# The gate stage opens with the third pair's products on the first block, and VectorE forms every sum there

**Trace summary.** One profiled execution on the slowest core, in us unless ns is written; L12 is line 12 of the kernel. 1 busy time (PEld: TensorE's weight loads), 2 busy tenths in 40 slices (PEclk: granted clock), 3 DMA queues, 4 the chain that ended last, 5 costly groups with the idle time before them and its releaser, 6 DMA issues.

```text
span 2892.2 us, 40124 instructions
## 1 busy us (share of the span) xinstructions
PE 2838.6 (98%) x14954; PEld 2337.1 (81%) x14954; DVE 1975.5 (68%) x3350; ACT 1327.4 (46%) x2386; POOL 156.2 (5%) x138
## 2 busy tenths in 40 slices
...
GB/s 289 159 143 106 127 176 117 189 105 98 158 67 119 102 109 95 93 281 182 135 117 115 116 107 127 146 102 128 111 123 138 77 95 90 103 110 132 294 135 103
DMA packets 144930, 384.58 MB, mean 133 GB/s; under 512 B 39008, under 2 KB 39264, under 8 KB 135776
## 3 DMA queue, kind: packets, MB, share of 16 engines
...
...
## 4 chain that ended last, share of the span: by engine, by line
PE 86%; DVE 7%; ACT 2%; DVEq 2%; DMA 1%; issue 1%; SPq 1%; POOL 0%
PE gb L2365 26%; PE mb L2409 22%; PE gb L2409 19%; PE gb L2783 5%; PE gb L2395 4%; PE mb L2627 2%; PE mb L2600 1%; PE mb L2622 1%; PE mb L2528 1%; DVE tmp_c L1997 1%; DVE inv_c L2000 1%; ACT sc L1306 1%; DVE w_lo L1551 1%; PE mb L2693 1%; DMA lc_u<-scratch_u 1%
## 5 line engine op out<-in xcount | busy, mean ns | idle before, releaser
L2365 PE MATMUL gb<-h_hi,w_hi 128*128 128x512 f32 x1024 | 408.5, 399 | 3.3 <-DVE w_lo L1551 2.9
L2365 PE MATMUL gb<-h_lo,w_hi 128*128 128x512 f32 x1024 | 406.6, 397 | 0.0
L2365 PE MATMUL gb<-h_hi,w_lo 128*128 128x512 f32 x1024 | 406.2, 397 | 0.0
L1551 DVE TENSOR_TENSOR w_lo<-w_raw,w_hi 128x1024 fp32r<-128x1024 f32 x216 | 262.9, 1220 | 79.6 <-ACT w_hi L1027 78.6
L1027 ACT ACTIVATE w_hi<-w_raw 128x1024 fp32r<-128x1024 f32 x216 | 227.9, 1055 | 87.4 <-PE gb L2783 40.7
L2365 PEld LDWEIGHTS gb<-h_hi,w_hi 128*128 128x128 f32 x1024 | 193.1, 189 | 51.8 <-issue 6.5
L2365 PEld LDWEIGHTS gb<-h_lo,w_hi 128*128 128x128 f32 x1024 | 193.1, 189 | 42.8 <-issue 5.1
L2365 PEld LDWEIGHTS gb<-h_hi,w_lo 128*128 128x128 f32 x1024 | 193.1, 189 | 40.2
L2409 PE MATMUL mb<-t_hi,fw_hi 128*128 128x512 f32 x528 | 208.1, 394 | 12.0 <-DVE t_lo L1723 9.9
L2409 PE MATMUL mb<-t_hi,fw_lo 128*128 128x512 f32 x528 | 207.1, 392 | 0.0
L2409 PE MATMUL mb<-t_lo,fw_hi 128*128 128x512 f32 x528 | 207.0, 392 | 0.0
...
## 6 DMA issues: line engine op xcount, KB each, us to landing
w_raw<-in_wstream SPq DMA_DIRECT2D x216, 512.0 KB, 3.6
...
td_raw<-scratch_hid SPq DMA_DIRECT2D x154, 256.0 KB, 3.1
w_raw<-in_wgate SPq DMA_DIRECT2D x66, 512.0 KB, 7.1
...
raw_last<-in_wgate SPq DMA_DIRECT2D x22, 512.0 KB, 3.6
...
```

The costliest lines, as they stand in the source:

```text
L1551: dve.tensor_tensor(w_lo[s][:, :], w_raw[s][:, :], w_hi[s][:, :].bitcast(fp32), ALU.subtract).then_inc(w_ready.sem, 1)
L2365: last = pe.matmul(bank(j), w, r, start=(i == 0), stop=(i == n - 1))
```

**Old kernel.**

- median of three runs: 2892.95 us
- the profiled execution: 2893.9 us, its span 2892.2 us
- TensorE busy: 2838.6 us, 98% of the span
- VectorE, ScalarE, GpSimd busy: 1975.5, 1327.4, 156.2 us
- mean granted TensorE clock: 0.992 of 2.4 GHz

**Task.**

```python
x = x + gate1 * token_mixers(h, ...)
h = modulate(rms_norm(x, norm2_g), shift2, scale2)
x = x + gate2 * swiglu(h, w_gate_up, w_down)

def swiglu(h, w_gate_up, w_down):
    gate, up = split(h @ w_gate_up, 2)     # 1024 -> 2 * 2816
    return (silu(gate) * up) @ w_down
```

**Change tried.** The first two products of pair 2 move from steps 14 and 15 to steps 4 and 5, ahead of all five places. For this the gate tile of pair 2 is loaded first into the buffer of pair 0's up tile, the up tile follows once step 5's weights are split, and pair 2's gate tile is loaded a second time later. Products 1, 4, 6 and 7 now have three banks in turn (6, 7, 5) instead of two. The sums c11 of pairs 0 and 1 move to another place in memory and are formed right after the t1 tiles. `first_sums` goes, and VectorE does its fourteen operations at the points where they are needed. Product 5's weight sums of pairs 0 and 1, which VectorE formed before the second block's tiles, now come among them.

```diff
 def gate_order():
-    order = [(i, p) for p in (1, 2, 5, 6, 3, 7, 4) for i in range(2)] + [(2, 2), (2, 1)]
+    order = [(i, p) for p in (1, 2) for i in range(2)] + [(2, 1), (2, 2)]
+    order += [(i, p) for p in (5, 6, 3, 7, 4) for i in range(2)]
...
 def sum_tasks():
-    first = (2, 3, 8, 9, 10, 11) + tuple(range(12, N_GATE))
+    first = (2, 3, 10, 11, 12, 13, 14, 5) + tuple(range(15, N_GATE))
...
     def bank_of(i, p):
-        return flat_bank(6 + i % 2 if p in (1, 4, 6, 7) else i % 2 if p == 2 else 2 + i % 2)
+        return flat_bank((6, 7, 5)[i % 3] if p in (1, 4, 6, 7) else i % 2 if p == 2 else 2 + i % 2)
...
-                        load_raw(v)
+                        load_raw(v, 4 if v == 1 else v)
+                    if i == 1:
+                        sp.wait_ge(p_ready.sem, p_ready.at(be, GATE_AT[2, 2] + 1))
+                        load_raw(1)
...
-                def first_sums(b):
...
-                    first_sum(b, 6)
-                    first_sum(b, 7)
-                    pool.drain()
-                    first_sum(b, 8)
-                    first_sum(b, 9)
...
-                    for k in range(4):
-                        pool.tensor_tensor(xs[:, 4 + k, :], xs[:, 4 + k, :], xs[:, k, :], ALU.subtract).then_inc(tp_raw.sem, 1)
...
                 low(b, 3)
-                weight_sum(b, 4)
+                low(b, 4)
                 norm_mean(which)
-                weight_sum(b, 5)
-                low(b, 4)
                 low(b, 5)
                 dve.wait_ge(stored.sem, stored.at(b + 1, 0))
...
+                first_tile(0)
+                first_tile(1)
+                tile_low(be, 5, 0)
+                weight_sum(b, 6)
+                weight_sum(b, 7)
+                tile_low(be, 5, 1)
+                first_tile(2)
                 low(b, 6)
                 low(b, 7)
+                first_tile(3)
+                tile_low(be, 5, 2)
+                tile_low(be, 5, 3)
+                for n in (2, 3):
+                    after_step(b, n)
+                weight_sum(b, 8)
+                weight_sum(b, 9)
+                low(b, 8)
+                low(b, 9)
...
+                for k in range(4):
+                    dve.tensor_tensor(x1[:, k, :], x1[:, 4 + k, :], x1[:, k, :], ALU.subtract).then_inc(tp_raw.sem, 1)
+                weight_sum(b, 12)
+                weight_sum(b, 13)
...
-                for n in (2, 3, 8, 9, 10, 11):
+                for n in (10, 11, 12, 13):
                     after_step(b, n)
...
-                elif p in (1, 2, 5) and i >= 2:
-                    pe.wait_ge(gate_sums.sem, gate_sums.at(be, SUM_TASKS[i - 2, {1: "hid", 2: "c11", 5: "c12"}[p]]))
+                elif p == 1:
+                    if i >= 3:
+                        pe.wait_ge(gate_sums.sem, gate_sums.at(be, SUM_TASKS[i - 3, "hid"]))
+                elif p in (2, 5) and i >= 2:
+                    pe.wait_ge(gate_sums.sem, gate_sums.at(be, SUM_TASKS[i - 2, {2: "c11", 5: "c12"}[p]]))
...
-                for n in range(4):
+                for n in range(6):
```

More of the change, by code:

```diff
@@ L205, in act_tasks @@
 def act_tasks():
-    order = [(i, name) for name in ("snap1", "snap5", "snap2", "silu1") for i in range(2)]
-    for i, p in GATE_ORDER[8:]:
+    order = [(0, "snap1"), (1, "snap1"), (2, "snap1")]
+    order += [(i, name) for name in ("snap5", "snap2", "silu1") for i in range(2)]
+    for i, p in GATE_ORDER[10:]:
         if p in (1, 5, 6):
@@ L297, in layer_program @@
     z_act = sb("z_act", [P, DN_HEADS, BLK])
-    c_sum = [[at(f"c_sum{q}{k}", [P, BLK], fp32, place_v + (2 * q + k) * 2048)[0] for k in range(2)] for q in range(3)]
+    c_sum = [[at(f"c_sum{q}{k}", [P, BLK], fp32, place_v + (2 * q + k) * 2048)[0] for k in range(2)] if q else None for q in range(3)]
     place_z = top[0] - 8192
@@ L301, in layer_program @@
     w_sb = [at(f"w_sb{k}", [P, FW], fp32, o + 2048 * k)[0] for k in range(2)]
+    c_sum[0] = [at(f"c_sum0{k}", [P, BLK], fp32, top[0] + k * 2048)[0] for k in range(2)]
     n_sqb = sb("n_sqb", [P, 2, BLK])
@@ L598, in layer_program @@
     slots = [sum(raw_slot(step) == k for step in range(N_DOWN_STEPS)) for k in range(6)]
-    gate_loads = [16 * (2 * NFT // 4) if k < 4 else 0 for k in range(6)]
+    gate_loads = [16 * (2 * NFT // 4 + (k == 1)) if k < 4 else 0 for k in range(6)]
     f_loaded = [Signal(raw_in[k], gate_loads[k] + 16 * slots[k]) for k in range(4)]
```

115 lines of the change are left out of this document (52 added, 63 removed).

**Estimate beforehand.** VectorE paces the gate stage's openings; TensorE bounds the rest. Both openings: 2 x (6.7 VectorE - 5.4 products + 1.65 slow clock) = +5.9 us, median 2898.8 us, chance 0.53; own range 2896 to 2902, overall 2890 to 2903.5.

**After the run.** The kernel needs nearly the same time, 0.26% more.

The changed kernel takes 2898.98 us in the median of 18 runs (2895.24 to 2905.34), the kernel before, run beside it, 2892.51 us (18 runs): a ratio over all runs of 1.0026 with a 95% interval of 1.0020 to 1.0033. The medians differ by 6.5 us; 5.9 had been forecast.

A forecast was written before the change was run, and what follows sets the result against it.

The forecast's parts named there:

- GpSimd's part (+4.8, +4.7): VectorE's list up to place 4, per block: eight t3 and t4 differences add 4.8 us, six weight sums 4.7 us.
- Product 5's sums and the two splits (+1.6, +1.2): VectorE's list per block: product 5's two weight sums add 1.6 us, two more weight splits before place 4 1.2 us.
- Contention (-8.4): VectorE's instructions on two tiles in memory run longer beside GpSimd; without its work 8.4 us a block go.
- Waits for ScalarE (+2.8): VectorE idles for ScalarE's splits and copies at b22, t3 and smaller hand-offs: 2.8 us more a block, bounds 0 and 4.
- The sum, and the waits on the way: VectorE's release of place 4 moves 6.7 us later a block; step 5's new 4.7 us wait for c11 costs nothing.
- The load: Pair 0's up tile, loaded after step 5's split, lands with about a microsecond to spare before VectorE's sum: 0 cost.
- Place 4 and the slow clock (+1.65): TensorE waits 5 us ahead of place 4, then 3.3 us at half speed lose 1.65 us a block; bounds 0 and 3.15.
- Against it, 5.4 us of products: Two products done ahead of the second block's tiles take 5.4 us a block off TensorE's work behind place 4's release.
- Full clock at place 4: Rival, chance 0.19: a shorter wait ahead of place 4 leaves TensorE's clock full; +2.6 us, 2895.6 us.
- the faster side: Rival, chance 0.13: hand-offs hidden and weight sums at 0.60, VectorE's term falls to +2.5; -5.8 us, 2887.1 us.
- The up tile: Rival, chance 0.12: pair 0's up tile lands at 832.9 us, 0.8 us late in VectorE's list; +7.5 us, 2900.4 us.
- GpSimd is what slowed VectorE: Rival denying this, chance 0.03: VectorE's 8.4 us a block stay, +16.8 us on top; 2915.6 us.

The follow-up runs named there:

- Experiment 3: The changed kernel with fourteen unread 128x512 subtractions on GpSimd behind the first scaled tile of each opening; 2919.5 us, ratio to before 1.0093.
- Experiment 5: The changed kernel with the two c11 sums moved up behind the second t1 split in VectorE's list; 2897.47 us, ratio to before 1.0018.
- 6: The changed kernel with product 7's two weight sums moved ahead of the b22 splits; 2893.64 us, ratio to before 1.0009.
- experiment 4: The changed kernel with thirteen unused matmuls of 512 columns behind place 3, filling TensorE's wait ahead of place 4; 2895.69 us, ratio to before 1.0011.
- 7: The changed kernel with the two c22 sums ahead of the two c12 sums; 2898.09 us, ratio to before 1.0025.
- experiment 1: The kernel before with only pair 2's two products moved ahead; GpSimd keeps its weight sums and differences; 2892.21 us, ratio to before 0.9999.
- experiment 9: Changed kernel, VectorE's list reordered and shortened: paired scalings and weight sums share drains, pair 1's product 5 sum before the first scaling; 2885.09 us, ratio to before 0.9977.

**Why the prediction was right.**

**GpSimd's part (+4.8, +4.7).** Right. The t3 and t4 differences take 686 ns each and follow each other by 0.60; a weight sum behind its drain follows the one before by 830.05 - 829.26 = 0.79 us, where 0.78 was set.

**Product 5's sums and the two splits (+1.6, +1.2).** Right: both sums stand inside the list, at 829.26 and 830.05 us.

**Contention (-8.4).** Right, and the step that the sum most depended on. The groups of the earlier trace rows, in the changed kernel:

```profile
L1698 DVE SCALAR_TENSOR_TENSOR t_lo<-xs,mod_b,t_hi 128x512 fp32r<-128x512 f32 x4 | 3.0, 748 | 0.1
L2186 DVE TENSOR_TENSOR xs<-x,xs 128x512 f32<-128x512 f32 x4 | 2.8, 694 | 0.4
...
L1698 DVE SCALAR_TENSOR_TENSOR b_lo<-x,mod_b,b_hi 128x512 fp32r<-128x512 f32 x4 | 2.7, 745 | 0.9 <-ACT b_hi L1084 0.9
L1639 DVE TENSOR_TENSOR fw_lo<-w_sa,fw_hi 128x512 fp32r<-128x512 f32 x4 | 2.7, 688 | 0.1
```

1508, 962, 1252 and 1769 ns have become 748, 694, 745 and 688. Experiment 3 brings the long ones back with idle work on GpSimd. Together the busy time grew by 44.87 - 41.10 = 3.8 us; the terms make 4.8 + 4.7 + 1.6 + 1.2 - 8.4 = 3.9.

**Waits for ScalarE (+2.8).** Right: VectorE's idle time went from 2.0 to 4.8 us, 0.89 of it at b22 and 0.89 at t3. I had written 0.6 for the idling before, from the groups alone, and 1.0 and 1.4 for the new waits; the difference of 2.8 came out, its two ends did not.

**The sum, and the waits on the way.** Right. +6.7 in block 1 and +7.2 in block 3 against +6.7. Step 5 starts 12.54 us behind the first scaling (12.4 predicted) behind a wait of 4.50 (4.7), b22 is there at 30.10 (29.9), t3 at 39.34 (39.1). Experiment 5 shows that the wait of step 5 is no cost.

**The load.** Right that it costs nothing. It was issued at 822.30 us and landed 3.6 us later, 3.4 us ahead of the sum that reads it, more than the one microsecond that I gave it.

**Place 4 and the slow clock (+1.65).** The size was right: place 4 took 7.05 and 6.88 us in place of 5.44, +1.6 and +1.4. Two steps on the way were not. The wait ahead of it was 3.18 us and not 5.0, because place 3 itself started at the slow clock behind its wait of 3.48 us and ended later, where I had counted it at full speed; the release of place 4 was not moved by that. And the length of the slow stretch is no constant: 1.4 to 3.0 us behind waits of 3.2 to 4.8 us in the changed kernel and in experiments 5 and 6, so that 1.65 was a lucky pick within the bounds of 0 and 3.15. The upper bound was misread, too: of the 6.30 us at 0.50 TensorE was busy for 4.20, so that stretch loses 2.1 us and not 3.15. What I had not seen at all is that VectorE is still behind when pair 2's c22 sum is wanted, 70 us from the first scaling. In the changed kernel TensorE comes there just late enough not to wait. So the slow stretch costs what was predicted, but giving it back, or giving back part of the wait ahead of it, brings little (experiments 4 and 7).

**Against it, 5.4 us of products.** Right: the difference of 179.7 and 174.3 to 174.6 above is 5.1 to 5.4. But the two halves of the change do not add up in time: by the marks 1.4 + 0.5 = 1.9 us for the pair moved alone and 5.9 + 5.7 = 11.6 for GpSimd emptied alone make 13.5, and together they cost 6.1. The moved pair puts its own work on VectorE's list, and beside a running GpSimd that work is long: in experiment 1 the four t1 splits take 949 ns in the mean, where they took 685 before, and four `w_sa` splits 1492, where they take 688 in the changed kernel.

**The rivals.** Full clock at place 4 did not come about. VectorE's list was longer, so the faster side fell as the change stands; its conditions (hand-offs hidden, sums without their drains) are part of what experiment 9 met, and it did become faster. The up tile was in time. The sum of that rival was off: 825.4 + 7.1 is 832.5 us and not 832.9, so the tile would have been 0.4 us late and the time 2899.7. GpSimd is what slowed VectorE.

What stays open: block 3 loses 0.3 us more than block 1 ahead of the first weight sum (an idle of 0.44 us for which the profile shows no releaser; the load that the sum reads had been issued at 2245.72 us and landed 3.4 us later, some 4 us before), why the slow stretch behind like waits is of such different length, and what makes up the rest of the 3.3 us in experiment 4. The short list was not tried beside a GpSimd that keeps its part, so what emptying GpSimd is worth there is not shown.
